# Requesting the second tile's rows ahead of weight pieces 3 to 6, and starting the second tile three pieces behind the first instead of four

## The chip, the cores and the metric

The kernel runs on all 8 cores of one Trainium2 chip; every core does one prompt sequence and a share of the sample sequences. The time is device microseconds of the slowest core.

## The reference, cut to what matters

A decoder of two layers is applied to a prompt (here one sequence of 16 + 2048 tokens of 1024 channels per core). The part that matters here is its very beginning, the RMS norm and the input projection of layer 0 with its short convolution:

```python
h = x * rsqrt(mean(x * x) + EPS) * norm_mix[0]      # x: tokens x 1024
proj = h @ gdn_w_in                                 # 1024 x 4112: q, k, v, gate z, two logits per head
qkv = silu(causal_conv4(proj[:, :3072]))            # 24 blocks of 128 channels, 4 taps
z = proj[:, 3072:4096]                              # 8 blocks of 128 channels
```

After it come the l2 norms of q and k, the gated delta rule by chunks, an output projection, a ConvFFN, a pooling mixer and a second ConvFFN.

## The kernel before, in words

A core's tokens are cut into six tiles: tile 0 has 272 columns (16 + 128 + 128), tiles 1 to 4 have 384, the last 384 with the samples. Channels lie on the partitions. Weights come in pieces; a piece of the input projection P holds two blocks of 128 output channels ("items"), is 1 MB of f32 in HBM and becomes 512 KB of bf16 in one of NW = 7 slots of WS. P has 16 pieces, so 32 items per tile. They are used in the order P_MIXED (line 201): one gate piece, eight pieces of q, k, v, one gate piece, four of q, k, v, two gate pieces. Numbers of pieces below are places in that order, 0 to 15.

**The front.** Tiles 0 and 1 go through P together, because both use the pieces that arrive as f32. Every engine runs the same loop `for t in range(32 + LAG)`: item t of tile 0, and, from t = LAG = 8 on, item t - LAG of tile 1; so tile 1 is eight items, four pieces, behind. The loading of tile 1 is spread over the steps by FRONT_LOADS (line 203), as load slots 0 to 16: slots 0 to 3 are the squares of the rows (GpSimd the even blocks, line 984, ScalarE the odd ones, line 992), slot 6 the eight matmuls with ones that sum them (line 1003), slot 7 ScalarE's logarithm and exponential (lines 1013, 1015), slots 8 to 15 VectorE's eight norms (line 1021). Each engine takes a step's slots ahead of the step's items. Before, slots 0 to 3 stand in step 4, 4 to 7 in step 5, 8 to 11 in step 6 and the rest in step 7.

**An item** is eight matmuls (line 1112 with a left edge of three columns for q, k, v, line 1103 for a gate) into one of five PSUM banks; ScalarE makes the last tap and for three blocks of four another one (lines 1162, 1166); VectorE adds the other two or three (line 1226); GpSimd adds ScalarE's second one (line 1073); ScalarE applies SiLU (line 1145). A gate item needs only ScalarE (line 1171). A bank is free again when VectorE (or ScalarE for a gate) is done with it.

**The requests.** SP's queue (q1) carries the row vectors, the rows of tile 0 in four groups of two channel blocks, then, once the last group of tile 0 has landed (the wait on ldx03, line 822), the constants (cst, line 823) and the rows of tile 1 in four groups (line 929), and behind them the writes of every bf16 piece back to HBM, for later tiles (line 896, each behind a wait for its piece). GpSimd's queue (q0) carries the weight pieces (line 874): piece 0 first, pieces 1 and 2 between tile 0's squares, and then, lines 785 to 788, pieces 3 to 6, the small weights wba and the masks msk, all at once. Pieces from 7 on wait for a slot: pool_proj of tile 1 requests piece 7 + j in its step for item 2j + 2, when tile 1 is done with piece j.

**VectorE** copies its constants ahead of step 8 (lines 742 to 750): it waits for cst, and then for msk, before item 8 of tile 0 and item 8 - LAG of tile 1.

**The end of the front.** TensorE sums the squares for tile 0's decay factors in step 33, takes the next matmuls of that chain in step 35 (line 1255) and the last after the loop (line 1267); tile 1's logits (line 1236) come with its item 31.

Of the kernel before, what the change touches and what calls it, by code (L numbers as in the profile page):

```python
# [98 lines left out]
NW = 7  # L99
# [99 lines left out]
RS_PSUM = {"F0": 7, "M": 1, "F1": 7}  # L199
STAGE_X = {"F0": "O", "M": "F0", "F1": "M", "Y": "F1"}  # L200
P_MIXED = (12,) + tuple(range(8)) + (13,) + tuple(range(8, 12)) + (14, 15)
LAG, FRONT_G, FRONT_T = 8, 12, 24
FRONT_LOADS = {4: (0, 1, 2, 3), 5: (4, 5, 6, 7), 6: (8, 9, 10, 11), 7: (12, 13, 14, 15, 16)}
P_GATES = (12, 13, 14, 15) + tuple(range(12))
MERGE = ("0", "1")
DN = [(0, 0), (1, 0), (0, 1), (1, 1)] + [(dc, half) for dc in range(2, 8) for half in range(2)]
# [8 lines left out]
def p_order(k):  # L215

    return P_GATES if k < NTL and TILES[k].last else P_MIXED
# [161 lines left out]
class Program:  # L379
# [281 lines left out]
    def tensor(self, e):  # L661
# [6 lines left out]
        for t in range(32 + LAG):  # L668
            for s in FRONT_LOADS.get(t, ()):
                self.pe_load(pe, 1, s)  # L670
# [25 lines left out]
    def scalar(self, e):  # L696
# [7 lines left out]
        for t in range(32 + LAG):  # L704
            for s in FRONT_LOADS.get(t, ()):
                self.act_load(act, 1, s)
# [22 lines left out]
    def vector(self, e):  # L729
# [6 lines left out]
        for t in range(8):  # L736
            for s in FRONT_LOADS.get(t, ()):
                self.dve_load(dve, 1, s)
# [33 lines left out]
    def gpsimd(self, e):  # L772
        pool, S = Eng(e), self.S
        side = [self.pool_chunk(pool, j) for j in range(NTL)]
        self.pool_weight(pool, 0)
        e.memset(self.ones_m[:], 1.0 / 1024.0)
        e.memset(self.XH["P"][:], 0.0).then_inc(*S["iniP"].mark("ones"))
        for s in range(4):
            self.pool_load(pool, 0, s)
            if s in (1, 3):  # L780
                self.pool_weight(pool, 1 + s // 2)
        pool.wait_ge(S["iniP"], "ones")
        for s in range(4, LOAD_SLOTS):
            self.pool_load(pool, 0, s)
        for n in range(3, NW):
            self.pool_weight(pool, n)
        e.dma_start(out=self.wba[:].rearrange("p a f -> p (a f)"), in_=self.wba_d).then_inc(*S["wba"].mark(0))
        e.dma_start(out=self.msk[:], in_=self.masks_d).then_inc(*S["msk"].mark(0))
        for ap, val in ((self.S32, 0.0), (self.S16, 0.0), (self.XH["F0"], 0.0), (self.XH["F1"], 0.0), (self.HP, 0.0), (self.ones_1, 1.0)):
            e.memset(ap[:], val)  # L790
        e.memset(self.ones_f[:], 1.0).then_inc(*S["iniP"].mark("zeros"))
        pool.wait_ge(S["iniP"], "zeros")
        first, second = self.pool_proj(pool, 0, None), self.pool_proj(pool, 1, None)
        for t in range(32 + LAG):
            for s in FRONT_LOADS.get(t, ()):
                self.pool_load(pool, 1, s)
            if t < 32:
                next(first)
            if t >= LAG:
                next(second)  # L800
        pool.wait_ge(S["cst"], 0)
        pool.wait_ge(S["iniD"], "nexpA")
        pool.wait_ge(S["msk"], 0)
        self.pool_decay(pool, 0)
        self.pool_convert(pool, W_BASE["M"])
        pool.wait_ge(S["zpe"], 1, "ss")
        for who in self.front:
            if who == "T":
                self.pool_decay(pool, 1)
            elif who != "G":  # L810
                next(side[who])
        for k in range(NTL):
            self.woven(k, "A", itertools.chain(self.pool_pre(pool, k), self.pool_up(pool, k, 0), self.pool_down(pool, k, 0)), side)
            self.woven(k, "B", self.pool_proj(pool, k + 2, k), side)
            self.woven(k, "C", itertools.chain(self.pool_up(pool, k, 1), self.pool_down(pool, k, 1)), side)

    def sync(self, e):
        sp, S = Eng(e), self.S
        side = [self.sp_chunk(sp, j) for j in range(NTL)]
        e.dma_start(out=self.vecs[:], in_=self.vecs_d).then_inc(*S["vec"].mark(0))  # L820
        self.sp_rows(sp, 0)
        sp.wait_ge(S["ldx03"], 0)
        e.dma_start(out=self.cst[:], in_=self.consts_d).then_inc(*S["cst"].mark(0))
        self.sp_rows(sp, 1)
        self.sp_keep(sp, 0)
        for i in p_order(0):
            self.sp_weight(sp, self.place[0, "P", i])
        for who in self.front:
            if who not in ("G", "T"):
                next(side[who])  # L830
        for k in range(NTL):
            self.woven(k, "A", itertools.chain(self.sp_pre(sp, k), self.sp_up(sp, k, 0), self.sp_down(sp, k, 0)), side)
            self.woven(k, "B", self.sp_proj(sp, k + 2, k), side)
            self.woven(k, "C", itertools.chain(self.sp_up(sp, k, 1), self.sp_down(sp, k, 1)), side)
        for i in range(4):
            self.sp_final(sp, NTL - 1, i)
        for n in ["stst", "prec", "sty"] + ["srec%d" % i for i in range(NSS)]:
            e.wait_ge(S[n].sem, S[n].n)
# [1563 lines left out]
```

## Time and profile before

| what | value |
|---|---|
| median of 3 runs | 2088.57 us (2088.43 to 2246.09) |
| the profiled execution | 2088.68 us |
| its span (first to last instruction, slowest core, core 1) | 2087.1 us, the cores 2072.9 to 2087.1 |
| TensorE, VectorE, ScalarE, GpSimd busy | 85%, 67%, 56%, 44% of the span |
| 16 DMA engines | 373.16 MB moved, mean 179 GB/s |

The profiled execution is 1.6 us longer than its span, for what lies around the first and last instruction. Busy shares are averages over very different stages; the change touches only the first 135 us.

### The profile page before, as it was taken

What the parts mean: (1) busy time and instruction counts of PE and PEld (TensorE: products, weight loads), DVE (VectorE), ACT (ScalarE), POOL (GpSimd) and SP (SyncE); (2) the same over time, 40 slices, a digit from 0 to 9 for tenths busy, and PEclk for the clock granted to TensorE, in tenths of its full rate; (3) what the DMA queues carried; (4) which work ended last, traced back from release to release, by engine and by line L of the source; (5) the groups of instructions that cost most, each with busy time, mean ns of one, the idle gap of its engine ahead of it and who ended that gap; (6) DMA issues with size and microseconds to landing.
All of it is one profiled execution on the core that took longest, in us unless ns stands there. A gap on an engine that the chain in (4) does not pass through costs nothing.

```text
span 2087.1 us, 46814 instructions; the slowest of 8 cores (2072.9 to 2087.1 us)
## 1 busy us (share of the span) xinstructions
PE 1768.5 (85%) x14974; PEld 1170.0 (56%) x14974; DVE 1405.9 (67%) x2546; ACT 1163.0 (56%) x2473; POOL 918.9 (44%) x1109
## 2 busy tenths in 40 slices
PE   4888687787798978998988988986999969899497
PEld 2556566556555645555645655664565635468295
DVE  2844676676377587667687667677848568576583
ACT  3854466586257477547477628556736525155182
POOL 3651344465335475434284425252433355523531
PEclk8976799999899999999999999999999979999699
DMA  9760399879997959987857769753465566986254
GB/s 211 152 122 2 63 169 167 242 131 190 193 224 171 235 136 192 177 225 197 213 164 201 189 180 194 192 203 124 142 193 161 158 218 223 310 288 183 87 187 143
DMA packets 113324, 373.16 MB, mean 179 GB/s; under 512 B 12720, under 2 KB 14896, under 8 KB 112560
## 3 DMA queue, kind: packets, MB, share of 16 engines
q1 hardware_dynamic: 86272, 283.15, 41.7%
q0 software_dynamic: 26816, 87.03, 27.9%
q8 instruction: 129, 2.11, 0.4%
q14 instruction: 107, 0.88, 0.2%
HBM read 390.96 MB, written 70.90 MB: 221 GB/s over the span
## 4 chain that ended last, share of the span: by engine, by line
PE 54%; DVE 11%; DMA 11%; issue 10%; ACT 8%; POOL 4%; SPq 0%; DVEq 0%; ACTq 0%; POOLq 0%
PE pb L1112 23%; PE pb L1526 13%; DMA WS<-wts 4%; DVE arena L1226 4%; PE pb L1779 3%; DMA w<-WS 3%; PE pb L1114 2%; DMA WS<-w 2%; DMA xT<-xin 2%; DVE U L1021 2%; PE pb L1103 2%; PE pb L1003 2%; DVE U L1694 1%; PE pb L1950 1%; PE pb L1961 1%
## 5 line engine op out<-in xcount | busy, mean ns | idle before, releaser
L1112 PE MATMUL pb<-U,WS 128*128 128x386 bf16 (+5 forms) x5376 | 969.2, 320 | 49.7 <-DVE arena L1226 26.5
L1226 DVE SCALAR_TENSOR_TENSOR arena<-pb,vecs_sb,arena 128x384 f32<-128x384 f32 (+3 forms) x1398 | 804.4, 601 | 209.8 <-ACT arena L1439 92.1
L1112 PEld LDWEIGHTS pb<-U,WS 128*128 128x128 bf16 x5376 | 514.0, 100 | 331.8 <-issue 101.0
L1439 ACT ACTIVATE arena<-pb,vecs_sb 128x384 f32<-128x384 f32 (+2 forms) x528 | 344.8, 658 | 238.0 <-PE pb L1112 200.4
L1503 POOL TENSOR_TENSOR arena<-arena 128x384 bf16<-128x384 f32 (+2 forms) x264 | 241.1, 914 | 424.2 <-ACT arena L1453 372.6
L1526 PE MATMUL pb<-arena,WS 128*128 128x384 bf16 (+1 forms) x2112 | 378.2, 321 | 15.3 <-POOL arena L1503 5.9
L2057 ACT ACTIVATE arena<-pb 128x256 bf16<-128x256 f32 (+1 forms) x447 | 178.7, 421 | 209.4 <-PE pb L1968 86.5
L1526 PEld LDWEIGHTS pb<-arena,WS 128*128 128x128 bf16 x2112 | 195.1, 98 | 116.9 <-issue 21.4
L874 POOL DMA_DIRECT2D WS<-wts x176 | 102.5, 583 | 236.1 <-DVE arena L1226 74.2
L984 POOL TENSOR_TENSOR U<-xT 128x384 bf16<-128x384 f32 (+1 forms) x96 | 78.3, 816 | 220.6 <-DVE xT L1562 165.3
L1562 DVE TENSOR_TENSOR xT<-pb,xT 128x384 f32<-128x384 f32 (+1 forms) x96 | 51.6, 538 | 178.6 <-PE pb L1526 178.3
L1114 PE MATMUL pb<-U,WS 128*128 128x128 bf16 x896 | 165.5, 232 | 0.0
L992 ACT ACTIVATE U<-xT 128x384 bf16<-128x384 f32 (+1 forms) x96 | 48.4, 505 | 190.6 <-DVE xT L1562 113.3
L2159 DVE TENSOR_TENSOR arena<-pb,msk 128x256 bf16<-128x256 f32 x230 | 93.9, 423 | 64.0 <-PE pb L1950 61.9
L1453 ACT ACTIVATE arena<-arena 128x384 f32<-128x384 f32 (+2 forms) x264 | 132.8, 504 | 2.7 <-DVE arena L1226 2.2
L1073 POOL TENSOR_TENSOR arena<-arena 128x384 f32<-128x384 f32 (+1 forms) x90 | 86.6, 967 | 73.3 <-DVE arena L1226 69.7
L1635 POOL TENSOR_TENSOR arena<-arena 128x384 f32<-128x384 f32 (+19 forms) x128 | 102.2, 828 | 22.2 <-DVE arena L1664 18.4
L1114 PEld LDWEIGHTS pb<-U,WS 128*128 128x128 bf16 x896 | 93.8, 105 | 0.5
L1162 ACT ACTIVATE arena<-pb,vecs_sb 128x384 f32<-128x384 f32 (+2 forms) x144 | 82.8, 575 | 18.8 <-PE pb L1112 15.3
L1103 PE MATMUL pb<-U,WS 128*128 128x384 bf16 (+1 forms) x384 | 74.7, 342 | 14.7 <-DVE arena L1226 6.0
L1145 ACT ACTIVATE arena<-arena 128x384 bf16<-128x384 f32 (+1 forms) x120 | 60.7, 507 | 41.8 <-POOL arena L1073 30.0
L1003 PE MATMUL pb<-U,ones_m 128*128 128x384 bf16 (+1 forms) x192 | 54.1, 352 | 31.5 <-POOL U L984 26.2
(228 smaller groups left out, 2325.8 us busy)
## 6 DMA issues: line engine op xcount, KB each, us to landing
WS<-w SPq DMA_DIRECT2D x254, 512.0 KB, 5.1
WS<-wts POOLq DMA_DIRECT2D x114, 512.0 KB, 10.3
WS<-w SPq DMA_DIRECT2D x130, 352.0 KB, 3.6
w<-WS SPq DMA_DIRECT2D x64, 512.0 KB, 9.0
WS<-wts POOLq DMA_DIRECT2D x62, 352.0 KB, 8.4
w<-WS SPq DMA_DIRECT2D x32, 352.0 KB, 6.2
xT<-xin SPq DMA_DIRECT2D x20, 384.0 KB, 11.8
xT<-xin SPq DMA_DIRECT2D x10, 768.0 KB, 10.3
```

Source lines behind the costliest of these rows:

```text
L874: pool.e.dma_start(out=self.WS[:, n % NW, 0:c], in_=self.wts[W_BASE[stage] + i, :, 0:c]).then_inc(*self.S["wp%d" % (n % NW)].mark(n))
L1003: pe.e.matmul(pb[:, 0:n], lhsT=self.ones_m[:], rhs=self.squares(k, sg, dc), start=(dc == 0), stop=(dc == 7)).then_inc(*S["nm"].mark(k, sg, ...
L1103: i = pe.e.matmul(pb[:, 0:n], lhsT=w[:, kc, c0:c0 + 128], rhs=xn[:, kc, 3:n + 3], start=(kc == 0), stop=(kc == 7))
L1112: i = pe.e.matmul(pb[:, 0:nP + H], lhsT=w, rhs=xn[:, 0:nP + H], start=(kc == 0), stop=(kc == 7), skip_group_check=st.last)
L1114: i = pe.e.matmul(groups(pb, nP + H, 16, H)[:, :, H:], lhsT=w, rhs=S8(xn[:, nP + H:nP + H + 128]), start=False, stop=(kc == 7), skip_group ...
L1226: return dve.e.scalar_tensor_tensor(out=acc, in0=pb[:, tap:tap + n], scalar=w, in1=acc, op0=ALU.mult, op1=ALU.add)
L1439: act.e.activation(out=self.acc(k, sg, s), in_=pb[:, 2:2 + st.wide(2)], func=AF.Identity, bias=self.vcol(fcb, fc), scale=self.vcol(fcw, 2 ...
L1453: act.e.activation(out=self.gate(k, sg, i), in_=self.acc(k, sg, 2 * i), func=AF.Silu).then_inc(*S["silu"].mark(k, sg, i))
L1503: ins = pool.e.tensor_tensor(out=h[:, 0:st.nP], in0=sa[:, 0:st.nP], in1=acc[:, 0:st.nP], op=ALU.mult)
L1526: ins = pe.e.matmul(pb[:, 0:n], lhsT=w[:, j, :], rhs=b["hT"][:, i, 0:n], start=(i == 0), stop=(i == 21))
L1635: e.e.tensor_tensor(out=sl(dst, lo, WW), in0=sl(src, lo, WW), in1=sl(src, lo - sh, WW - sh), op=ALU.add).then_inc(*S[mine].mark(k, g, dc, ...
L2057: cp = lambda out, in_, sc=1.0: act.e.activation(out=out, in_=in_, func=AF.Copy, scale=sc)
```

## The change

In the front's tables, LAG becomes 6, and the load slots of tile 1 move to steps 3 (0 to 3), 4 (4 to 7) and 5 (8 to 16). GpSimd no longer requests pieces 3 to 6, wba and msk ahead of its loop: in step 3 it requests piece 3 after squaring group 1 of tile 1's rows, piece 4 after group 2, piece 5 after group 3, and in step 4 piece 6, wba and msk. SP requests tile 1's rows after group 2 of tile 0's rows instead of group 3, and the constants behind them instead of ahead.

```diff
-LAG, FRONT_G, FRONT_T = 8, 12, 24
-FRONT_LOADS = {4: (0, 1, 2, 3), 5: (4, 5, 6, 7), 6: (8, 9, 10, 11), 7: (12, 13, 14, 15, 16)}
+LAG, FRONT_G, FRONT_T = 6, 12, 24
+FRONT_LOADS = {3: (0, 1, 2, 3), 4: (4, 5, 6, 7), 5: (8, 9, 10, 11, 12, 13, 14, 15, 16)}
...
-        for n in range(3, NW):
-            self.pool_weight(pool, n)
-        e.dma_start(out=self.wba[:].rearrange("p a f -> p (a f)"), in_=self.wba_d).then_inc(*S["wba"].mark(0))
-        e.dma_start(out=self.msk[:], in_=self.masks_d).then_inc(*S["msk"].mark(0))
...
         for t in range(32 + LAG):
             for s in FRONT_LOADS.get(t, ()):
                 self.pool_load(pool, 1, s)
+                if 0 < s < 4:
+                    self.pool_weight(pool, 2 + s)
+            if t == 4:
+                for n in range(6, NW):
+                    self.pool_weight(pool, n)
+                e.dma_start(out=self.wba[:].rearrange("p a f -> p (a f)"), in_=self.wba_d).then_inc(*S["wba"].mark(0))
+                e.dma_start(out=self.msk[:], in_=self.masks_d).then_inc(*S["msk"].mark(0))
...
         self.sp_rows(sp, 0)
-        sp.wait_ge(S["ldx03"], 0)
+        sp.wait_ge(S["ldx02"], 0)
+        self.sp_rows(sp, 1)
         e.dma_start(out=self.cst[:], in_=self.consts_d).then_inc(*S["cst"].mark(0))
-        self.sp_rows(sp, 1)
```

## Rows read from the trace of the kernel before

**Rows 1.** Spans and mean granted TensorE clock of three cores.
```profile
core 1: 2087.1 us, clock 0.924
core 2: 2085.3 us, clock 0.927
core 3: 2072.9 us, clock 0.929
```

**Rows 2.** Chain of waits to 60 us: start, length (us), what.
```profile
15.54 25.17 DMA xT<-xin
```

**Rows 3.** Timeline: start, length (us), queue, line, what, count.
```profile
13.34 2.83 SPq L929 DMA_DIRECT2D xT<-xin  x4
```

**Rows 4.** DMA issues, six windows (12.2, 13.0, 14.0, 14.7, 16.8, 17.3): us to landing.
```profile
WS<-wts POOLq DMA_DIRECT2D x1, 512.0 KB, 6.3
...
cst<-consts SPq DMA_DIRECT2D x1, 512.0 KB, 10.3
...
WS<-wts POOLq DMA_DIRECT2D x1, 512.0 KB, 12.5
...
WS<-wts POOLq DMA_DIRECT2D x1, 512.0 KB, 16.3
...
WS<-wts POOLq DMA_DIRECT2D x1, 512.0 KB, 27.3
...
msk<-masks POOLq DMA_DIRECT2D x1, 144.0 KB, 29.7
```

**Rows 5.** Timeline of GpSimd and VectorE, 28 to 57 us; idle time before in brackets.
```profile
28.05 0.82 POOL L984 TENSOR_TENSOR U<-xT 128x384 bf16<-128x384 f32 x1 [7.81 <-DMA xT<-xin]
...
40.84 0.83 POOL L984 TENSOR_TENSOR U<-xT 128x384 bf16<-128x384 f32 x1 [3.85 <-DMA xT<-xin]
...
49.59 1.70 DVE L1226 SCALAR_TENSOR_TENSOR arena<-pb,vecs_sb,arena 128x272 f32<-128x272 f32 x3
51.21 2.19 DVE L1021 SCALAR_TENSOR_TENSOR U<-xT,vecs_sb,rsP 128x384 bf16<-128x384 f32 x4
...
55.16 0.28 DVE L743 CAST neg<-cst 128x256 bf16<-128x256 f32 x1
...
56.63 22.98 DVE L1226 SCALAR_TENSOR_TENSOR arena<-pb,vecs_sb,arena 128x272 f32<-128x272 f32 x40 [0.31 <-DVE nexpA L747]
```

**Rows 6.** Timeline of TensorE: the first and last items with both tiles.
```profile
53.55 0.32 PE L1103 MATMUL pb<-U,WS 128*128 128x384 bf16 x1 [0.20 <-DVE U L1021]
...
54.65 1.48 PE L1103 MATMUL pb<-U,WS 128*128 128x384 bf16 x8
...
114.23 1.09 PE L1103 MATMUL pb<-U,WS 128*128 128x272 bf16 x8
```

**Rows 7.** Waits of TensorE, 60 to 135 us: total us, times, longest.
```profile
PE pb L1103 <- DMA WS<-wts: 3.2, 1, 3.2
PE pb L1112 <- DMA WS<-wts: 2.3, 2, 1.3
```

**Rows 8.** Busy us per engine in three stretches: PE, PEld, DVE, ACT, POOL, clock, DMA share, GB/s.
```profile
50.00:55.00 5.00, 2.56 (x16) 1.44 (x16) 4.13 (x10) 1.87 (x6) 0.00 (x0) 1.00 0.22 75
55.00:60.00 5.00, 4.19 (x30) 2.73 (x29) 4.27 (x12) 3.09 (x7) 2.61 (x4) 1.00 0.01 2
60.00:130.00 70.00, 60.94 (x453) 39.62 (x452) 50.33 (x96) 58.67 (x139) 44.55 (x60) 0.95 0.86 175
```

**Rows 9.** DMA issues from 60 to 130 us: count, KB each, median us to landing.
```profile
WS<-wts POOLq DMA_DIRECT2D x14, 512.0 KB, 7.2
```

**Rows 10.** Timeline of TensorE: tile 0's decay chain.
```profile
125.64 0.37 PE L1255 MATMUL pb<-arena,cst 128*128 128x24 f32 x2 [1.85 <-DVE arena L1349]
...
134.21 0.27 PE L1267 MATMUL pb<-idb,arena 128*72 128x128 bf16 x2 [0.47 <-POOL arena L1310]
```

**Rows 11.** Timeline of cores 2 and 3, in this order: tile 1's logits.
```profile
134.89 0.75 PE L1236 MATMUL pb<-wba_sb,U 128*128 128x16 bf16 x24
...
128.92 0.75 PE L1236 MATMUL pb<-wba_sb,U 128*128 128x16 bf16 x24
```

## The prediction

> **What bounds the kernel now.** I read the spans of the cores first [rows 1], for the time that counts, then the chain of waits over the first 60 us. There one piece stands out: from 15.54 us to 40.7 the end of the front waits for nothing but the rows of tile 1 [rows 2]. They were requested from 13.34 us on [rows 3], behind the constants, and land in four groups, the first at 28.0 and the fourth at 40.8 [rows 5]. The landings [rows 4] say why: piece 1 at 12.2 + 6.3 = 18.5 us, the constants at 23.3, piece 2 at 26.5, group 0 of the rows at 28.0, piece 3 at 31.0, and so on to group 3 at 40.8, ahead of the last piece at 43.6 (16.3 + 27.3). The two queues take turns, one transfer of each, though a piece is 1 MB of reads and a group 0.39 MB. So each group is held by a piece that nobody needs yet. From group 3 it takes until 53.9 (53.55 + 0.32) for tile 1's first item to be through, as its matmuls follow the norms [rows 6]. From there TensorE has both tiles' items: from the end of step 9 (54.65 + 1.48 = 56.1) to the end of step 31 (114.23 + 1.09 = 115.3) it does 22 steps in 59.2 us, of which 5.5 are waits for pieces [rows 6, 7]. Meanwhile the DMA engines, at 0.22 of their time from 50 us and 0.01 from 55 to 60, stand idle just before, because no slot is free, and then run at 0.86 [rows 8].
>
> **The change: when the rows land.** The request goes out about 1 us earlier and no longer behind the constants. q0 holds only pieces 1 and 2 until group 1 is squared. If nothing but the order changed, each group would still come 4.2 us after the one before ((40.8 - 28.0) / 3) [rows 5]; with group 0 in the place of the constants (23.3, less 1) that is 22.3 + 12.8 = 35 us, the late end. With the turns of [rows 4], group 0 follows piece 1 and group 1 follows piece 2. A piece takes 3.0 us of a turn (28.0 to 31.0) and a group 1.2 (4.2 - 3.0); from piece 1 at 18.5 this gives 19.7, 23.9, and, since q0 is then empty for as long as GpSimd squares (0.83), groups 2 and 3 at 25.1 and 26.3: the early end. The piece and the constants between 18.5 and 26.5 took 8.0 us where 4.2 to 5 would be expected from later turns, so some 3 us of unexplained slowness are in that stretch; I add them: group 3 at **29.5 us**, range 26 to 35. Before it was 40.8.
>
> The page "DMA: Bandwidth & Descriptors" of the Trainium skill (section "Queues, rings and completion order") says that each DMA engine goes round the queues that have work and changes over only at the end of a packet, some 9 to 17 descriptors. A group's 256 row segments over 16 engines are 16 of them and a piece's 128 rows are 8, so one transfer a turn is what it would give. The trace agrees in the order of landings. By the rule alone the rows would be in at 26 to 27 us; by the rows' own spacing of 4.2 us, at 35.
>
> **From the rows to the first joint steps.** Before, group 3 to the end of tile 1's first item took 53.9 - 40.8 = 13.1 us. In it lay three taps of item 6 of tile 0 between the fourth and fifth norm, 1.70 us [rows 5]. Now all eight norms stand in step 5, so 11.4 us: tile 1's first item is through at 29.5 + 11.4 = 40.9, in step 6. Without the waits a joint step takes (59.2 - 5.5) / 22 = 2.44 us. Steps 7 and 8 end at 45.8. But VectorE is behind: after the norms it has the taps of items 5, 6 and 7 (seven of 1.70 / 3 = 0.57, so 4.0 us) and the constants (56.63 - 55.16 = 1.5 us [rows 5]); from the last norm, a little before 40.9, that makes item 8 at about 46.4. There it waits for the masks, which is the new place of risk. They are last in q0: pieces 3 to 6 at 3.0 us each from about 26.5, alternating with the constants and the first writes. A write costs 1.2 to 1.5 (the last piece landed at 43.6 and DMA fell idle at about 51, 0.22 of the stretch from 50 to 55, with six of the seven writes left [rows 4, 8]). Four turns of 4.4 us make 44, and the masks came 47.0 - 43.6 = 3.4 us behind the last piece: 47.5. TensorE has about two items in hand, so I charge 1.4 us: end of step 8 at **47.2**. The TensorE clock, if it is granted only half for a while after the idle stretch, lies beside the norms and costs nothing here.
>
> **The joint steps.** From there, 23 steps of 2.44 are 56.1 us: step 31 ends at 103.3 instead of 115.3, 12.0 us earlier. In terms: 8.9 us at the start (56.1 - 47.2), less one more joint step (2.4), plus the 5.5 us of waits for pieces. These waits go because a piece is now requested one piece-time, 4.9 us, further ahead of its use, and a request takes 7.2 us to land [rows 9]. Whether all go is open: TensorE, VectorE and ScalarE are each at 0.72 to 0.87, DMA at 0.86 [rows 8]. Piece and write at 4.2 to 4.5 us fit into 4.9, not by much. I leave 1.5 us of waits.
>
> **The end of the front.** Two steps fewer with tile 1 alone are already in the count. Tile 0's chain through the decay factors, fixed to steps 33 and 35, took from 125.64 to 134.21, 8.6 us [rows 10], beside four items; now two lie behind it, so it can come out in the open. On the other side items 26 to 29 of tile 1 stand in steps 32 to 35 in place of 24 to 27, two of them gates that need no taps, so VectorE and ScalarE answer sooner. From step 31's end to line 1267 were 18.9 us. If the chain is as long as before, they stay; if it comes sooner by the matmuls of the two items that TensorE no longer has in this stretch (2 x 1.48 = 3.0 us [rows 6]), 15.9 are left. I take 17.9, near the first, since the row at 125.64 waited for VectorE and not for TensorE: a gain of 1.0. Other parts of the edit: the memsets of GpSimd now run before its requests, in time when it was idle for 7.81 us [rows 5], so nothing; the constants land about 35 us and are first read at about 45, nothing (if that cover were gone, VectorE would wait for them where it waits for the masks).
>
> **Does it last to the end?** The cores are an experiment already made. Cores 2 and 3 differ at tile 1's logits by 134.89 - 128.92 = 6.0 us [rows 11] and at the end by 12.4 [rows 1]; so an earlier front isn't given back, though the excess shows some us of scatter. I carry it one to one, less half a us.
>
> Sum: 12.0 - 1.5 + 1.0 - 0.5 = 11.0 us. Against the profiled execution, 2088.7 - 11.0 = 2077.7, and this execution stands at the median of the runs (2088.57): **2078 us**.
>
> **Rivals.**
> A, rows late (0.18). The 4.2 us spacing holds, group 3 lands at 35: 5.5 us of the gain go, 5.5 are left: 2083. For it: the unexplained slow stretch up to 26.5. Against: what caused the spacing, a full q0, is gone.
> B, the stream of weights becomes the bound (0.12). If piece and write need the 5.2 us at which 14 requests went out from 60 to 130 us, the last pieces come just in time, and all of the 5.5 us of waits stay: 11.0 - 4.0 = 7.0, so 2082. Against it: that pace was set by the slots, not by the DMA.
> C, given back later (0.08): the stages behind, up to 2087, hide it: 2088. Speaks against it: [rows 1, 11].
> D, slower (0.06). The masks. VectorE stands at its wait with everything behind it. If pieces 3 to 6 don't overlap but each needs its 7.2 to 8 us [rows 9], requested from about 28 on, piece 6 lands at 60 and the masks at 63.5. Step 8 then ends at about 64, step 31 at 120: 4.8 us later than before, with the 1.0 of the end and no waits for pieces about 4: 2093. It decides from masks landing at 59 us (47 + 12). For it: the masks were 3.4 us behind the last piece though small. Against: q0 had pieces following each other at 4.2 us.
>
> My own case: 0.56, with 2070 to 2084.
>
> **How the numbers follow.** With early rows the masks still hold VectorE, so only their 1.4 us and perhaps 1 more are to be had at the start; no waits left give 1.5, the short chain 2.0: some 6 us more, 2072, and with the scatter between executions 2070. The late side takes in A, B and part of C: 2087. About 0.05 lie below and 0.13 above. A change of 2% is 42 us, about what a measurement of this kernel can tell from none; only something that I don't see would reach it: faster 0.01, within 0.98, slower 0.01.
>
> **What would show it.** GpSimd's squares of the fourth group (line 984) at 28 to 32 us, the constants' copies (line 743) at about 45, the masks landing near 47; no DMA idle time from 50 to 60; waits for WS from 60 on below 2 us; step 31 near 103; line 1267 near 121 to 124. It is wrong if group 3 lands after 35, if VectorE idles over 3 us ahead of item 8, if TensorE's waits for pieces stay at 5, or if the 11 us at the end of the front are not there at the end.

## The result, and the profile of the changed kernel

The changed kernel takes 2080.45 us (median of 5 runs, 2076.36 to 2083.95) where the kernel before takes 2088.76: a ratio of 0.9957, with a 95% interval of 0.994 to 0.9973, so 9.0 us less, between 5.6 and 12.5. The forecast was 2078 us, 11.0 less. A second measurement of the same two, on another chip (below), gave 0.9982 with 0.9963 to 1.0001. In some executions the cores of one die (0 to 3, or 4 to 7) are granted less of the clock and the time is several per cent longer (2246.09 us for the kernel before), and ratios and means below leave out such executions, such dies and, in the profiled executions of e2 and e10, cores 2 to 5 and cores 0 and 1, which were granted 0.81 from 60 us on. The profiled execution took 2076.36 us with a span of 2074.8 us on its slowest core, 12.3 us below the span before. It is read on that core, core 3; the code has moved down by three lines, so line 1267 is now 1270, line 1236 is 1239 and line 984 is 987.

The spans of two cores, as in [rows 1]:

```profile
core 1: 2072.9 us, clock 0.929
...
core 3: 2074.8 us, clock 0.925
```

The chain of waits over the first 60 us (start, length, what) answers to [rows 2]. The rows of tile 1 now end at 27.0 us instead of 40.7. In their place stands a wait that the kernel before didn't have, for the masks, from 31.05 to 52.9:

```profile
12.86 14.13 DMA xT<-xin
...
31.05 21.84 DMA msk<-masks
```

The DMA issues at 25.5, 30.0 and 31.05 us (time to landing last) answer to [rows 4]. Piece 2, issued at 13.7, lands at 26.0; piece 3 is requested at 25.5, after the square of group 1, and lands at 35.5; piece 6 lands at 50.2, the masks at 52.9.

```profile
WS<-wts POOLq DMA_DIRECT2D x1, 512.0 KB, 10.0
...
WS<-wts POOLq DMA_DIRECT2D x1, 512.0 KB, 20.2
...
msk<-masks POOLq DMA_DIRECT2D x1, 144.0 KB, 21.8
```

The timeline of GpSimd and VectorE answers to [rows 5]: the squares of groups 1 and 3, the constants, and VectorE's first tap of item 8 with the idle time before it:

```profile
24.75 0.83 POOL L987 TENSOR_TENSOR U<-xT 128x384 bf16<-128x384 f32 x1 [6.68 <-DMA xT<-xin]
...
28.51 0.84 POOL L987 TENSOR_TENSOR U<-xT 128x384 bf16<-128x384 f32 x1
...
43.64 0.28 DVE L743 CAST neg<-cst 128x256 bf16<-128x256 f32 x1
...
53.12 7.47 DVE L1229 SCALAR_TENSOR_TENSOR arena<-pb,vecs_sb,arena 128x272 f32<-128x272 f32 x13 [8.32 <-DMA msk<-masks]
```

These rows show the whole trade. Everything up to the constants is 11.5 us sooner than before (43.64 against 55.16), and then VectorE stands still for 8.3 us. TensorE, five items ahead of it, has filled all five PSUM banks and stands still for 6.7 us. Its timeline answers to [rows 6, 10, 11]:

```profile
54.37 19.97 PE L1115 MATMUL pb<-U,WS 128*128 128x387 bf16 x120 [6.68 <-DVE arena L1229]
...
105.12 1.09 PE L1106 MATMUL pb<-U,WS 128*128 128x272 bf16 x8
...
116.44 0.37 PE L1258 MATMUL pb<-arena,cst 128*128 128x24 f32 x2 [1.79 <-DVE arena L1352]
...
122.26 0.27 PE L1270 MATMUL pb<-idb,arena 128*72 128x128 bf16 x2 [0.35 <-POOL arena L1313]
```

Step 31 ends at 106.2 us, 9.1 us sooner; line 1270 comes at 122.26 instead of 134.21, 12.0 us sooner. (That sets core 3 beside core 1, the slowest core of each execution. Over all eight cores line 1270 comes 11.0 us sooner.) The waits of TensorE from 60 to 135 us (total, times, longest) answer to [rows 7]. The two rows that named WS are gone on this core (core 7 has 1.7 us of them); the longest is now:

```profile
PE pb L1258 <- DVE arena L1352: 1.8, 1, 1.8
```

The stretch from 60 to 130 us, as in [rows 8], has the DMA engines at 0.97 instead of 0.86:

```profile
60.00:130.00 70.00, 65.90 (x574) 44.09 (x572) 47.70 (x101) 64.54 (x155) 51.28 (x74) 0.93 0.97 183
```

### The profile page after: what moved, and what is told of

Read it like the earlier page. It is cut to its first block, busy times and chain, and to the rows that moved or that the text cites. A ratio compares the mean times of both kernels' runs of the same rounds, so it can differ in the third digit from the quotient of the medians.

```text
span 2074.8 us, 46811 instructions; the slowest of 8 cores (2059.7 to 2074.8 us)
## 1 busy us (share of the span) xinstructions
PE 1767.6 (85%) x14974; PEld 1171.0 (56%) x14974; DVE 1407.0 (68%) x2546; ACT 1163.0 (56%) x2473; POOL 918.9 (44%) x1109
## 4 chain that ended last, share of the span: by engine, by line
PE 56%; DVE 12%; issue 11%; ACT 9%; DMA 7%; POOL 4%; DVEq 0%; ACTq 0%; SPq 0%; POOLq 0%
PE pb L1115 24%; PE pb L1529 13%; DVE arena L1229 5%; PE pb L1782 3%; PE pb L1117 2%; DMA WS<-wts 2%; PE pb L1106 2%; DMA w<-WS 1%; DVE U L1024 1%; PE pb L1006 1%; DVE U L1697 1%; PE pb L1953 1%; PE pb L1964 1%; ACT arena L1442 1%; DMA xT<-xin 1%
## 5 line engine op out<-in xcount | busy, mean ns | idle before, releaser
L1115 PE MATMUL pb<-U,WS 128*128 128x386 bf16 (+5 forms) x5376 | 971.0, 320 | 50.6 <-DVE arena L1229 29.0
L995 ACT ACTIVATE U<-xT 128x384 bf16<-128x384 f32 (+1 forms) x96 | 48.4, 505 | 179.2 <-DVE xT L1565 112.9
L1165 ACT ACTIVATE arena<-pb,vecs_sb 128x384 f32<-128x384 f32 (+2 forms) x144 | 83.1, 577 | 16.1 <-PE pb L1115 13.0
L1721 PE MATMUL pb<-U,arena 128*128 128x384 bf16 (+1 forms) x96 | 29.2, 376 | 58.5 <-DVE U L1697 29.3
## 6 DMA issues: line engine op xcount, KB each, us to landing
xT<-xin SPq DMA_DIRECT2D x10, 768.0 KB, 10.2
```

Source lines behind the costliest of these rows:

```text
L1115: i = pe.e.matmul(pb[:, 0:nP + H], lhsT=w, rhs=xn[:, 0:nP + H], start=(kc == 0), stop=(kc == 7), skip_group_check=st.last)
```

## The experiments

One row is used for all of them: the start of line 1270 (1267 in kernels with the old line numbers), the last link of tile 0's decay chain, where the front ends. Its mean over the eight cores is 133.3 us before and 122.4 in the changed kernel. The table gives for each kernel the mean over the cores of the start of the fourth group's square, of the masks' landing and of that line, all from one profiled execution; then the ratio of times, where it was measured; and last by how many us the mean span of the cores lies below that of the kernel before on the same chip. The last column takes every execution, and of each the dies whose four cores were all granted 0.92 of the clock or more. It averages over many cores where the time is that of one, and is known to about 1 us (e5, e6 and e7 rest on four, one and three dies and are less sure).

| kernel | fourth square | masks land | line 1270 | ratio to before (95%) | mean span, less by |
|---|---|---|---|---|---|
| before | 40.4 | 47.0 | 133.3 | 1 | |
| changed | 28.0 | 52.7 | 122.4 | 0.9957 (0.994 to 0.9973) | 11.3 |
| e1: masks' wait moved | 29.0 | 54.5 | 117.0 | 0.9913 (0.9891 to 0.9936) | 14.5 |
| e2: masks requested first | 30.3 | 28.8 | 117.8 | 0.9933 (0.9903 to 0.9962) | 14.6 |
| e3: lag of four pieces | 28.8 | 53.3 | 132.2 | 0.9984 (0.9956 to 1.0012) | 1.7 |
| e4: requests of before | 41.1 | 47.7 | 127.3 | 0.9965 (0.9951 to 0.9979) | 5.3 |
| e5: writes held | 28.2 | 43.5 | 118.6 | | 12.7 |
| e6: constants first | 30.2 | 56.3 | 126.4 | | 5.1 |
| e7: pieces first | 32.9 | 48.3 | 119.0 | | 12.4 |
| e8: e1, two pieces behind | 28.2 | 53.3 | 119.8 | 0.9958 (0.994 to 0.9975) | 14.4 |
| e9: changed, again | 28.4 | 53.7 | 123.6 | 0.9982 (0.9963 to 1.0001) | 7.9 |
| e10: pieces first, timed | 33.0 | 48.4 | 119.7 | 0.994 (0.9921 to 0.9958) | 11.9 |
| e11: masks' wait moved, timed | 28.2 | 53.5 | 116.0 | 0.9928 (0.9894 to 0.9961) | 15.2 |

e1 to e4 ran on one chip, e5 to e8 on another, e9 to e11 on a third. Three kernels were profiled twice, on two chips, and their line 1270 moved by 0.7 to 1.2 us between the two (122.4 and 123.6, 117.0 and 116.0, 119.0 and 119.7); a difference of 1 us between rows of the table says nothing. For the changed kernel the last column has 11.3 on one chip, against a single execution of the kernel before, and 7.9 on another.

### e1 and e2: what the late masks cost

In e1 VectorE waits for the masks behind the loop; the requests are unchanged:

```diff
         dve.wait_ge(S["iniD"], "nexpA")
-        dve.wait_ge(S["msk"], 0)
         for t in range(8, 32 + LAG):
...
                 self.dve_decay(dve, 0, 2)
+        dve.wait_ge(S["msk"], 0)
         self.dve_decay(dve, 1, 1)
```

> VectorE's wait for the masks moved from ahead of item 8 to behind the loop, ahead of the first decay step of tile 1; every request as in the changed kernel. Theory 1, the masks' late landing is what the front lost (TensorE idle for 6.7 us at 47.7): line 1270 comes about 6 us sooner (at about 116 instead of 122.3), the time falls by 5 to 6 us from the changed kernel's, to about 2075. Theory 2, the stream of pieces is the next bound (DMA engines already at 0.97 from 60 us on): TensorE gets back 5 us or more of waits for WS after 60 us, and line 1270 moves by less than 2 us.

In e2 the masks are requested behind piece 2 and the wait stays:

```diff
+        e.dma_start(out=self.msk[:], in_=self.masks_d).then_inc(*S["msk"].mark(0))
         for ap, val in ((self.S32, 0.0), (self.S16, 0.0), ...
...
                     self.pool_weight(pool, n)
                 e.dma_start(out=self.wba[:].rearrange("p a f -> p (a f)"), in_=self.wba_d).then_inc(*S["wba"].mark(0))
-                e.dma_start(out=self.msk[:], in_=self.masks_d).then_inc(*S["msk"].mark(0))
```

> The masks requested ahead of GpSimd's memsets, behind piece 2, instead of behind piece 6; the wait of VectorE stays ahead of item 8. Theory 1: the masks land at 26 to 29 us, well before 44.8, and this kernel is as fast as the one whose wait is moved, within 1 us; the rows of tile 1 come at most 1 us later. Theory 2 (stream bound): no faster than the changed kernel by more than 2 us, waits for WS in its place.

Line 1270 came at 117.0 in e1, 5.4 us sooner than in the changed kernel, and in e2 at 117.8, with the masks landed at 28.8. (The rows came later than expected in e2: its fourth square starts 1.2 us behind that of e1, 2.3 behind the changed kernel's.) The issue in e2, at 14.68 us on core 6:

```profile
msk<-masks POOLq DMA_DIRECT2D x1, 144.0 KB, 14.0
```

So the masks' landing is what the changed kernel loses at its front; two kernels that remove it in different ways agree within 1 us. Theory 2 is not what bounds the changed kernel, but it is what comes next. On core 4 of e1 TensorE waits again for pieces, between 45 and 125 us:

```profile
PE pb L1115 <- DMA WS<-wts: 4.4, 2, 3.1
```

Over the cores of e1 these waits are 0 to 4.9 us, mean 1.8, in the changed kernel 0 on seven cores of eight. So the next bound shows, and 5.4 us came of the expected 6.

### e3 and e4: the lag alone, the requests alone

e3 is the changed kernel with `LAG, FRONT_G, FRONT_T = 8, 12, 24`.

> The changed kernel with tile 1 four pieces behind again (LAG 8), rows and requests as changed. If three pieces instead of four is what takes TensorE's waits for pieces away, they are back at 3 to 6 us after 60 us and line 1270 comes 3 to 6 us later than at LAG 6 (125 to 128). If the earlier rows alone did it, line 1270 stays within 1.5 us of 122.3. The masks' wait stays at about 8 us in both.

e4 has LAG 6 and the new table of load slots, and every request where it was before:

```diff
-LAG, FRONT_G, FRONT_T = 8, 12, 24
-FRONT_LOADS = {4: (0, 1, 2, 3), 5: (4, 5, 6, 7), 6: (8, 9, 10, 11), 7: (12, 13, 14, 15, 16)}
+LAG, FRONT_G, FRONT_T = 6, 12, 24
+FRONT_LOADS = {3: (0, 1, 2, 3), 4: (4, 5, 6, 7), 5: (8, 9, 10, 11, 12, 13, 14, 15, 16)}
```

> LAG 6 and the load slots in steps 3 to 5 as in the changed kernel, but all requests in the order of before (pieces 3 to 6, wba, masks at once; rows behind the constants). If the earlier rows carry the start: the fourth group of rows is back at 40 to 43 us, no wait for masks (they land at 47), tile 1's first item through at about 52, line 1270 at 129 to 131: 3 to 5 us sooner than before, 7 to 9 us later than the changed kernel. If the lag carries it all: line 1270 near 122.

The two parts don't add up: the requests alone (with the new load slots) give 1.1 us (133.3 to 132.2), the lag alone 6.0 (to 127.3), both together 11.0. The last column of the table agrees: 1.7, 5.3 and 7.9 to 11.3. The lag gave more than expected in both: 125 to 128 was expected for e3, 129 to 131 for e4. Core 3 of e3, waits of TensorE from 60 to 135 us:

```profile
PE pb L1115 <- DMA WS<-wts: 4.9, 3, 2.2
```

At LAG 8 the waits for WS are back (0.4 to 5.7 us over the cores, before 3.0 to 6.4), at LAG 6 they are zero on every core of e4. Their mean is 4.7 us in e3 and 0.2 in the changed kernel, so they are 4.5 us of the 9.8 between the two. Another 2.5 lie behind step 31: from the logits of tile 0 (line 1239) to line 1270 pass 18.7 us in e3 and 18.8 before, but 16.2 in the changed kernel, since two items of tile 1 fewer stand there. The rest, some 2.8 us, is spread over the steps and I can't place it. And the earlier rows alone are worth almost nothing because in e3, too, VectorE reaches item 8 soon and then waits for the masks. They land at 53.3 on the mean; the kernel before began item 8 at 56.2 on the mean (copies at 54.7, and 1.5 us), so little of the lead is left. VectorE on core 3:

```profile
55.48 2.53 DVE L1229 SCALAR_TENSOR_TENSOR arena<-pb,vecs_sb,arena 128x272 f32<-128x272 f32 x5 [9.51 <-DMA msk<-masks]
```

### e5: the writes in the other queue

```diff
         self.sp_rows(sp, 1)
         e.dma_start(out=self.cst[:], in_=self.consts_d).then_inc(*S["cst"].mark(0))
+        sp.wait_ge(S["msk"], 0)
         self.sp_keep(sp, 0)
```

> The changed kernel, but SP waits for the masks before it issues the first write of a bf16 piece, so that pieces 3 to 6 and the masks share the DMA engines with the constants alone. If the writes are what brings the masks to 52.9 us instead of the forecast 47.5, the masks land 4 to 6 us sooner (47 to 49), VectorE's idle time ahead of item 8 falls from 8.3 to 3 to 4 us, and line 1270 comes 2 to 5 us sooner (117 to 120). If pieces are slow for another reason (4.2 to 5.3 us each), the masks stay above 51.

The masks land at 43.5 us, 9.2 sooner, more than expected, and VectorE doesn't wait for them on any core. On core 1 the issue at 30.88:

```profile
msk<-masks POOLq DMA_DIRECT2D x1, 144.0 KB, 13.2
```

So the writes were the delay: with them, pieces 4, 5 and 6 land 4.2, 5.3 and 5.2 us apart in the changed kernel (on core 1: 4.5, 4.8 and 5.6), without them 3.4, 3.6 and 2.7 (core 1: issued 25.33, 27.73, 29.11, 29.84, landing after 7.5, 8.5, 10.7 and 12.7 us). Line 1270 came at 118.6, within the expected range, but 1.6 us later than in e1. The writes must go out sometime, and then TensorE waits for pieces: 1.1 to 5.6 us over the cores, mean 3.5 against 1.8 in e1. Core 1, from 45 to 125 us, the longest such row:

```profile
PE pb L1116 <- DMA WS<-wts: 3.5, 2, 2.7
```

### e6 and e7: which queue brought the rows forward

e6 puts SP's order back (wait for group 3 of tile 0, the constants, then the rows), and keeps GpSimd's new one:

```diff
-        sp.wait_ge(S["ldx02"], 0)
-        self.sp_rows(sp, 1)
+        sp.wait_ge(S["ldx03"], 0)
         e.dma_start(out=self.cst[:], in_=self.consts_d).then_inc(*S["cst"].mark(0))
+        self.sp_rows(sp, 1)
```

> The changed kernel with SP's old order: wait for group 3 of tile 0, the constants, then tile 1's rows. GpSimd's requests stay behind the squares. If one turn of the queue belongs to each transfer, the constants take the turn after piece 1 and every group comes one turn later: the fourth group's squares at 31 to 33 us instead of 28.5, the masks' landing later by 3 to 4 us too since pieces 3 to 6 hang on the squares, line 1270 at 124 to 127. If SP's order is of no account, all stay within 1 us.

e7 puts GpSimd's order back (pieces 3 to 6, wba and masks ahead of the memsets) and keeps SP's new one:

```diff
+        for n in range(3, NW):
+            self.pool_weight(pool, n)
+        e.dma_start(out=self.wba[:].rearrange("p a f -> p (a f)"), in_=self.wba_d).then_inc(*S["wba"].mark(0))
+        e.dma_start(out=self.msk[:], in_=self.masks_d).then_inc(*S["msk"].mark(0))
         for ap, val in ((self.S32, 0.0), (self.S16, 0.0), ...
...
                 self.pool_load(pool, 1, s)
-                if 0 < s < 4:
-                    self.pool_weight(pool, 2 + s)
-            if t == 4:
-                for n in range(6, NW):
-                    self.pool_weight(pool, n)
-                e.dma_start(out=self.wba[:].rearrange("p a f -> p (a f)"), in_=self.wba_d).then_inc(*S["wba"].mark(0))
-                e.dma_start(out=self.msk[:], in_=self.masks_d).then_inc(*S["msk"].mark(0))
```

> The changed kernel with GpSimd's old order: pieces 3 to 6, wba and the masks at once, ahead of the memsets; SP as changed. If it is the pieces in the other queue that hold the rows, the groups are 4.2 us apart again, the fourth one's squares at 35 to 38 us; the masks land at 44 to 49, VectorE reaches item 8 at 51 to 53 and doesn't wait for them, and line 1270 comes at 122 to 125. If SP's order brought the rows forward, they stay at 28 to 30 and line 1270 at 118 or sooner, as the masks are early.

In e6 the fourth square starts at 30.2, 2.2 us later than in the changed kernel (31 to 33 was expected), the masks land 3.6 us later (56.3) and line 1270 comes 4.0 us later. In e7 the squares on core 1:

```profile
23.52 0.83 POOL L984 TENSOR_TENSOR U<-xT 128x384 bf16<-128x384 f32 x1 [2.24 <-DMA xT<-xin]
28.31 0.83 POOL L984 TENSOR_TENSOR U<-xT 128x384 bf16<-128x384 f32 x1 [3.96 <-DMA xT<-xin]
32.38 0.83 POOL L984 TENSOR_TENSOR U<-xT 128x384 bf16<-128x384 f32 x1 [3.24 <-DMA xT<-xin]
```

The spacing is that of before again, 4.8 and 4.1 us: the pieces in the other queue do hold the rows. But the rows no longer stand behind the constants, so the fourth square is at 32.9 and not at 40.4: three fifths of the gain in the rows (7.5 of 12.4 us) come with SP's order alone. (Expected were 35 to 38; the first two groups get through sooner.) With GpSimd's order alone, in e6, four fifths come (10.2 us), so the two overlap and neither share is that of one cause. The masks land at 48.3, before VectorE asks at about 49.7, and line 1270 comes at 119.0, where 122 to 125 was expected: 3.4 us sooner than in the changed kernel, and 3.9 when both were profiled on one chip (e10 and e9). So **GpSimd's half of the change, holding pieces 3 to 6 and the masks behind the squares, costs more than it brings** as long as VectorE waits for the masks at item 8. With that wait moved the held order has the earlier line 1270 (e1's 117.0 against 119.0, and on one chip 116.0 in e11 against 119.7 in e10), and e7 has no time at that wait that moving it could give back.

### e8: still less lag

e1 with LAG 4, the load slots in steps 2, 3 and 4, and piece 6, wba and the masks requested in step 3:

```diff
-LAG, FRONT_G, FRONT_T = 6, 12, 24
-FRONT_LOADS = {3: (0, 1, 2, 3), 4: (4, 5, 6, 7), 5: (8, 9, 10, 11, 12, 13, 14, 15, 16)}
+LAG, FRONT_G, FRONT_T = 4, 12, 24
+FRONT_LOADS = {2: (0, 1, 2, 3), 3: (4, 5, 6, 7), 4: (8, 9, 10, 11, 12, 13, 14, 15, 16)}
...
-            if t == 4:
+            if t == 3:
```

> The kernel with the masks' wait moved, with tile 1 two pieces behind (LAG 4) and the load slots in steps 2 to 4. Theory A, the DMA stream bounds the joint steps by now (back to back landings 4.2 to 5.3 us apart, engines at 0.95 to 1.0): line 1270 within 1.5 us of the 117 of LAG 6, time within 2 us of it. Theory B, each piece less of lag still gains: line 1270 at 112 to 115, the time 3 to 5 us lower, and the waits for WS after 45 us (0 to 4.9 us) gone.

Both theories missed: the waits for WS are gone on every core, as B has it, but line 1270 comes at 119.8, 2.8 us later than in e1. TensorE on core 1, the logits of tile 1 and the last two links of tile 0's chain:

```profile
112.86 0.75 PE L1239 MATMUL pb<-wba_sb,U 128*128 128x16 bf16 x24
113.47 0.38 PE L1258 MATMUL pb<-arena,cst 128*128 128x24 f32 x2
119.36 0.40 PE L1270 MATMUL pb<-idb,arena 128*72 128x128 bf16 x2 [5.28 <-POOL arena L1313]
```

Tile 1 is done at 113.6, and TensorE then waits 5.3 us for the chain of tile 0, which hangs on steps 33 and 35. With two items less behind it nothing is left to cover it: this wait is 0.5 to 1.7 us over the cores at LAG 8 (before), 0.4 to 2.1 at LAG 6 (changed) and 5.3 on all eight here. Line 1270 doesn't rank the two lags by itself, though. Tile 1's logits come sooner in e8 than in e1 (113.3 against 114.8 on the mean), the mean spans lie the same below the kernel before (14.4 and 14.5 us), and the two ratios (0.9958 and 0.9913) are from two chips. Which of the two lags is better in the end stays open; what is shown is that at line 1270 a piece less gains nothing more.

### e9 to e11: does the lead last, on one chip

> The changed kernel unaltered, as the measure beside which the next two stand on the same chip: 8 to 10 us below the kernel before, line 1270 at 122 to 123 on the mean of the cores.

> The changed kernel with GpSimd's old order of requests, as profiled before with line 1270 3.4 us sooner than in the changed kernel (118.9 against 122.4). If a lead at the front lasts to the end, its time is 2 to 5 us below the changed kernel's; if leads of this size are lost on the way, the two stand within 1 us of each other or the other way round.

> The changed kernel with the masks' wait behind the loop, as profiled before with line 1270 at 117.0, 5.4 us sooner than in the changed kernel. If leads last, its time is 4 to 7 us below the changed kernel's and 1 to 3 us below the one with the old order of requests, so the fastest of the three; if not, within 2 us of the changed kernel.

By its ratio the changed kernel gained only 3.8 us here (0.9982, interval 0.9963 to 1.0001, so 0 to 7.7 us of 2088), less than expected and than at first, with line 1270 at 123.6. The kernel with the old order of requests is at 0.994, 8.8 us below it by the ratios ((0.9982 - 0.994) x 2088), and the one with the masks' wait moved at 0.9928, 11.3 us below it. The order of the three is that of line 1270 (123.6, 119.7, 116.0), but 8.8 and 11.3 us are more than the leads there (3.9 and 7.6) and more than was expected; each ratio is known to 4 to 7 us only. Part of it is the granted clock: of the eight executions behind e9's ratio five, at 2090 to 2093 us, have a core that was granted only 0.914 to 0.920, and the other three, at 2080 to 2085, have none below 0.922. The mean spans of the table's last column leave such dies out. There e9, e10 and e11 lie 7.9, 11.9 and 15.2 us below the kernel before, so e10 is 4.0 and e11 7.3 us below the changed kernel, as their leads are and as was expected. **A lead at the front lasts to the end**, with some loss: over e1 to e11 the mean span falls by about nine tenths of what line 1270 does. e10 and e11 can't be told apart by their ratios; by the mean spans e11 is 3.3 us ahead. e11, as e1, is faster than both kernels of the study: 0.9913 and 0.9928 in two measurements, where the changed kernel has 0.9957 and 0.9982. All of these are differences of less than 1%.

## Why the prediction came out right in sum, point by point

- **What bounds the front.** The rows behind the constants and the pieces: e6 and e7 show both holds, 2.2 us for the one and 4.9 for the other when they are put back singly.
- **When the rows land.** Forecast 29.5 us, measured about 28.0 (the square of group 2 starts at 27.13, that of group 3 directly behind it; ScalarE's square of group 3 at 28.1). Of the two readings, one transfer a turn (26.3) was nearer than the old spacing (35). But two misses offset each other in it: each group came a turn sooner than I gave (group 0 in at 16.9 us, ahead of piece 1; group 1 at 24.6, ahead of piece 2), and piece 1 landed at 21.3 (11.91 + 9.4), not 18.5. The 3 us added for unexplained slowness are about what piece 1 was late, and no run explains those. The 26 to 27 us that I had worked out from the rule in the Trainium skill's "DMA: Bandwidth & Descriptors" (section "Queues, rings and completion order") came within 2 us of the row, with the same luck in it.
- **Tile 1's first item.** Forecast 40.9, measured 39.9 (37.55 + 2.39). VectorE at item 8: forecast 46.4, measured 44.8 (53.12 - 8.32).
- **The step that failed: the landing of the masks.** I put it at 47.5; it was 52.9 on this core and 52.7 on the mean. I let pieces 3 to 6 run from 26.5 at 4.4 us a turn. Piece 3 was requested at 25.5, but landed 10.0 us later, behind two groups of rows, the constants and the first write: 35.5, where the sum has 30.9. That is 4.6 of the 5.4 us. The next ones came 4.2, 5.3 and 5.2 us apart, 1.5 us more than three turns of 4.4, and the masks 2.7 behind the last piece instead of 3.4. VectorE stood still for 8.3 us, and more than 3 is one of the signs that the prediction itself had named for being wrong; so on this step it was. TensorE's stall was 6.7 us and not 1.4. The place was that of rival D, which would have decided at 59 us, but not its reason: the pieces did follow each other closer than 7.2 us. e1 shows the price, 5.4 us.
- **What made up for it.** When it stalled at 47.7 us, TensorE had steps 8 and 9 and the first item of step 10 behind it, five items and not the two I had counted, so that the end of its stall lay only 3.8 us behind my schedule (47.2 + 2.4 + 1.0 = 50.6 for that place) and not 5.3. The joint steps were as fast as said (54.37 to 106.2 us for steps 10 to 31 without one first item, about 2.4 each), and none of the 1.5 us of waits for pieces was left; step 31 ended at 106.2, forecast 103.3, or 104.8 with those waits. Behind it the chain was 2.8 us shorter, forecast 1.0 (134.21 - 115.3 = 18.9 against 122.26 - 106.2 = 16.1). So the front gave 12.0 us in this execution (11.0 on the mean of the cores), forecast 11.5. The sum came out by errors of opposite sign, not term by term.
- **The clock.** The prediction had a spell of half clock beside the norms, at no cost. There is one behind the stall: TensorE was granted 0.50 from 54.3 to 57 us, 0.61 from 57 to 60, and 1.00 from 60 to 70. VectorE, which sets the pace there, was busy for 0.89 of those two stretches, against 0.90 on the same core of e1 from 48 to 60 us at a clock of 1.00. So no cost of the clock shows in it.
- **Does it last.** Forecast one to one less half a us; the span fell by 12.3. The mean over all cores of VectorE's first decay step of the last tile, at 1437.6 us before, is at 1424.1, 13.5 sooner; of the spans 2081.6 and 2068.0. The medians moved less, by 8.3, and on the other chip the ratio gives 3.8, where the mean span of the cores fell by 7.9 and line 1270 by 9.7. The five executions of the changed kernel behind the first ratio scatter over 7.6 us with no core granted less than 0.922. What makes those scatter was not tried.
- **The rivals.** A (rows late, group 3 at 35) and C (given back later) didn't come about in the profiled execution. B (the stream) was not the bound in the changed kernel, but is nearly one: DMA at 0.97, and e1, e5 and e11 wait for pieces again. The DMA engines still idled, at 0.46 of their time from 57 to 60 us, where the prediction wanted no idle time.

## What to carry to other kernels

When transfers are put in a new order, follow the last and smallest one of the queue too: here 144 KB of masks, needed only much later but waited for at item 8, took 5.4 of the 16.3 us that e1 shows to be there at the front (133.3 to 117.0). A wait stands best directly ahead of its first use. And test the halves of such a change singly: SP's half with the new lag carried the gain, and GpSimd's half on top cost 3.4 us.

## What was not expected of the hardware

The writes of pieces back to HBM, 512 KB each, cost the loads beside them much more than I had taken (1.2 to 1.5 us a turn in the sum): with them held, the piece-to-piece time fell from 4.2 to 5.6 us to 2.7 to 3.6 and the masks came 9.2 us sooner. And of two transfers requested together on two queues the one can land long before the other: GpSimd's request of piece 1 ran from 11.91 to 12.51 us and SP's of group 0 (384 KB) from 12.00 to 12.34, and group 0 landed at 16.9 us, piece 1 at 21.3. The spacing of the later turns doesn't tell how such a first one goes.
